# A two-layer decoder step in fp32: masks and key decay accumulated in PSUM, query decay left out, fox softmax and sample decays moved forward, keys multiplied in place, page numbers read ahead

**Profile.** The page is one execution under the profiler, slowest core; times in us unless marked ns, Lnnn a source line. Parts: engine busy times, 40 slices in busy tenths (PEclk is TensorE's granted clock), DMA queues, the critical chain, the costliest instruction groups (busy, mean ns, idle before and its releaser), DMA issues.

```text
span 1565.0 us, 27920 instructions
## 1 busy us (share of the span) xinstructions
PE 1331.5 (85%) x9968; PEld 1243.1 (79%) x9968; DVE 924.3 (59%) x1496; ACT 624.3 (40%) x1041; POOL 219.4 (14%) x176
## 2 busy tenths in 40 slices
PE   5999989978577479999979999798966757799998
PEld 4999979966465279999979999798754636699996
DVE  3666356485654755664466654555766555566633
ACT  4565453233100255654455644433220003465544
POOL 1000011023332320000010000200333321200000
PEclk9999999967687689999989999899576967899998
DMA  6565563453552244555645656453445513355553
GB/s 217 163 188 171 149 206 119 124 156 117 156 176 75 86 135 135 174 182 155 186 141 166 193 155 177 145 182 94 146 153 162 162 40 111 93 178 186 162 167 100
DMA packets 286118, 234.15 MB, mean 150 GB/s; under 512 B 19898, under 2 KB 282018, under 8 KB 286056
## 3 DMA queue, kind: packets, MB, share of 16 engines
q1 hardware_dynamic: 286056, 233.37, 49.0%
HBM read 228.65 MB, written 5.37 MB: 150 GB/s over the span
## 4 chain that ended last, share of the span: by engine, by line
PE 75%; DVE 17%; issue 3%; ACT 3%; DMA 1%; SPq 0%; DVEq 0%; POOL 0%; ACTq 0%; POOLq 0%
PE ps L1399 19%; PE ps L1400 19%; PE ps L1401 19%; PE ps L1598 2%; PE ps L1696 2%; DVE wlo L898 2%; DVE s L1122 2%; DVE nlo L945 2%; PE ps L1543 1%; PE ps L1695 1%; DVE yt L928 1%; PE ps L1546 1%; PE ps L1512 1%; PE ps L1686 1%; ACT whi L591 1%
## 5 line engine op out<-in xcount | busy, mean ns | idle before, releaser
L1399 PE MATMUL ps<-nhi,whi 128*128 128x264 f32 x1936 | 564.1, 291 | 52.4 <-DVE nlo L945 35.1
L898 DVE TENSOR_TENSOR wlo<-raw,whi 128x1024 fp32r<-128x1024 f32 (+2 forms) x376 | 394.6, 1091 | 281.6 <-ACT whi L591 281.3
L1400 PE MATMUL ps<-nlo,whi 128*128 128x264 f32 x1936 | 558.6, 289 | 0.0
L1401 PE MATMUL ps<-nhi,wlo 128*128 128x264 f32 x1936 | 557.3, 288 | 0.0
L1399 PEld LDWEIGHTS ps<-nhi,whi 128*128 128x128 f32 x1936 | 374.9, 194 | 59.3 <-DVE nlo L945 28.4
L591 ACT ACTIVATE whi<-raw 128x1024 fp32r<-128x1024 f32 (+2 forms) x376 | 336.8, 945 | 187.0 <-PE ps L1401 109.8
L1400 PEld LDWEIGHTS ps<-nlo,whi 128*128 128x128 f32 x1936 | 375.2, 194 | 0.2
L1401 PEld LDWEIGHTS ps<-nhi,wlo 128*128 128x128 f32 x1936 | 373.3, 193 | 0.0
L1399 PE MATMUL ps<-hhi,whi 128*128 128x264 f32 x704 | 201.5, 286 | 9.1 <-DVE hlo L915 9.1
L1401 PE MATMUL ps<-hhi,wlo 128*128 128x264 f32 x704 | 200.8, 285 | 0.0
L1400 PE MATMUL ps<-hlo,whi 128*128 128x264 f32 x704 | 200.4, 285 | 0.0
(11 more groups left out here) (326 smaller groups left out, 1475.5 us busy)
## 6 DMA issues: line engine op xcount, KB each, us to landing
raw<-in_ffn_gate_dram SPq DMA_DIRECT2D x44, 1024.0 KB, 5.4
raw<-in_ffn_up_dram SPq DMA_DIRECT2D x44, 1024.0 KB, 5.3
raw<-in_ffn_down_dram SPq DMA_DIRECT2D x64, 704.0 KB, 4.5
raw<-in_w_in_dram SPq DMA_DIRECT2D x24, 1024.0 KB, 5.7
kslot<-in_cache_fox_k_dram SPq DMA_DIRECT2D x128, 128.0 KB, 2.7
vslot<-in_cache_fox_v_dram SPq DMA_DIRECT2D x128, 128.0 KB, 2.4
raw<-in_w_out_dram SPq DMA_DIRECT2D x8, 1024.0 KB, 5.0
kslot<-in_state_swa_k_dram SPq DMA_DIRECT2D x32, 128.0 KB, 2.6
```

What stands on the lines that cost most here:

```text
L898: tt2(wlo[s][:, a:b], raw[s][:, a:b], whi[s][:, a:b].bitcast(F32), ALU.subtract).then_inc(S(f"w_lo{s}"), 1)
L1399: mm(out, wh, hi_, start=first, stop=False)
L1400: mm(out, wh, lo_, start=False, stop=False)
L1401: return mm(out, wl, hi_, start=False, stop=last)
```

**Old kernel.**

| what | value |
|---|---|
| median of 3 runs (lowest, highest) | 1567.1 us (1566.97, 1568.5) |
| profiled execution, its own time | 1566.79 us |
| its span | 1565.0 us |
| mean granted TensorE clock | 0.887 |
| PE, DVE, ACT, POOL busy | 85%, 59%, 40%, 14% |
| chain that ended last | PE 75%, DVE 17%, issue 3%, ACT 3%, DMA 1% |
| mixer of the first layer | from about 313 us to about 545 us of the span |
| VectorE's sum of a page product, 128 x 2048 (L1122) | 2.27 us |
| GpSimd's page product, 128 x 2048 (L865) | 4.52 us mean, 16 of them |
| a key tile's DMA, 128 KB (L446), issue to landing | 2.7 us median |

**Reference program.**

```
def fox_attend(q, k, v, cum_k, cum_q, q_pos):
    s = einsum('nqhd,nkhd->nhqk', q, k) * HEAD_DIM ** -0.5      # 4 heads of 64
    s = s + cum_q[..., :, None] - cum_k[..., None, :]            # cum = cumsum(log forget gate)
    s = where(k_pos[None, :] <= q_pos[:, None], s, -inf)
    return einsum('nhqk,nkhd->nqhd', softmax(s, axis=-1), v)
```

**Patch.** Masks are held in the constants times 8 (the square root of the head size) and accumulated in PSUM by a product with the identity; the scale 1/8 is applied inside ScalarE's exponential, which now reads PSUM. The query's decay is the same for a whole row of scores and is left out of the fox scores and, for the delta rule's matrix, subtracted by VectorE as a value per partition. The key's decay is one product of 384 columns per head. The order of the work changes on all engines.

```diff
-    put("swa_mask", np.where(times > 0, np.log(np.maximum(times, 1)), NEG))
-    put("fox_mask", np.where(dist >= 0, 0.0, NEG))
+    put("swa_mask", HD ** 0.5 * np.where(times > 0, np.log(np.maximum(times, 1)), NEG))
+    put("fox_mask", HD ** 0.5 * np.where(dist >= 0, 0.0, NEG))
@@ SyncE: a slot of keys is free once VectorE has summed it; keys 0 and 1 before w_in ends
                     def keys(b):
-                        read_pages(b)
                         if use:
-                            sp.wait_ge(S(f"k_used{i}"), V(f"k_used{i}", use))
+                            sp.wait_ge(S("s_red"), V("s_red", 2 * b - 2))
-                    for s in range(2):
-                        sp.wait_ge(S(f"mm_done{s}"), V(f"mm_done{s}", M0["wo"]))
-                    sp.wait_ge(S("slot_zero"), V("slot_zero", 4))
-                    keys(0)
-                    vals(0)
+                    sp.wait_ge(S("slot_zero"), V("slot_zero", 2))
+                    for b in range(2):
+                        read_pages(b)
+                        keys(b)
+                    for b in (2, 3):
+                        read_pages(b)
...
                     for b in range(2):
                         queries(b)
-                    keys(1)
-                    vals(1)
+                    sp.wait_ge(S("slot_ones"), V("slot_ones", 2))
+                    sp.wait_ge(S("slot_zero"), V("slot_zero", 4))
+                    for b in range(2):
+                        vals(b)
+                    for b in (4, 5):
+                        read_pages(b)
@@ ScalarE: softmax(0), probs_out(0) ahead of the SiLU of tok, conv and the GELU; dt_ after them
+                    softmax(0)
+                    probs_out(0)
...
-                                act.activation(sl, sl, ACT.Exp, bias=..., accum_out=...)
+                                act.activation(smx[:, h, sl], ps[:, h, sl], ACT.Exp, scale=HD ** -0.5, bias=..., accum_out=...)
@@ GpSimd
-                        if b:
-                            pool.wait_ge(S("s_red"), V("s_red", 2 * b))
-                        tt_(prod[:, 0:NPG, :], kslot[:, i, 0:NPG, :], q_bc..., ALU.mult)
-                        tt_(prod[:, NPG:NKT, :], kslot[:, i, NPG:NKT, :], q_bc..., ALU.mult)
+                        tt_(kslot[:, i, 0:NPG, :], kslot[:, i, 0:NPG, :], q_bc..., ALU.mult)
+                        tt_(kslot[:, i, NPG:NKT, :], kslot[:, i, NPG:NKT, :], q_bc..., ALU.mult)
@@ VectorE: decay rows, then row_max(0) after conv(4), before sample_add(0)
-                    ts(rows[:, 0, :], fr, 8.0, None, ALU.mult)
-                    ts(rows[:, 1, :], fr, -8.0, None, ALU.mult)
-                    ts(rows[:, 2, :], gr, 1.0, None, ALU.mult)
-                    ts(rows[:, 3, :], gr, -1.0, None, ALU.mult).then_inc(S("rows"), 1)
-                    for t in range(3, NCT):
+                    ts(rows[:, 0:P], fr[:, 0:P], -8.0, None, ALU.mult)
+                    ts(rows[:, P:3 * P], fr, -8.0, None, ALU.mult)
+                    ts(rows[:, 3 * P:5 * P], gr, 1.0, None, ALU.mult).then_inc(S("rows"), 1)
+                    dve.wait_ge(S("dec_mm"), V("dec_mm", 1))
+                    dve.tensor_copy(bias[:, :, 0:NPG, :], ps[:, 6, 256:512]...)
+                    for t in (3, 4):
                         conv(t)
-                    tt2(dt_..., ps[:, 4:6, :]..., C("causal")..., ALU.add).then_inc(S("dt_masked"), 1)
-                    def masked(m, name):
+                    def row_max(m):
                         dve.wait_ge(S("scores"), V("scores", m + 1))
-                        ch(stt(smx, ps[:, 0:4, 0:384], HD ** -0.5, C(name)..., ALU.mult, ALU.add))
-                        red(small[:, 32:36], smx[:, :, 0:P], AX.X, ALU.max, negate=True)
-                        red(small[:, 36:40], smx[:, :, P:3 * P], AX.X, ALU.max, negate=True)
+                        red(small[:, 32:36], ps[:, 0:4, 0:P], AX.X, ALU.max, negate=True)
+                        ch(red(small[:, 36:40], ps[:, 0:4, P:3 * P], AX.X, ALU.max, negate=True))
+                        ts(small[:, 32:40], small[:, 32:40], HD ** -0.5, None, ALU.mult)
+                    row_max(0)
+                    for t in (5, 6):
+                        conv(t)
+                    probs_out(0)
+                    dve.wait_ge(S("gate_mm"), V("gate_mm", 3))
+                    for t in range(NT):
+                        for h in range(H):
+                            ins = stt(dt_[:, t, h * P:(h + 1) * P], ps[:, 6 + t, ...], cum[...], C("causal"), ALU.subtract, ALU.add)
@@ TensorE: page decays turned before the transposes of tok, their products after them, then the scores
-                            for c, qt, kt in ((0, 0, 0), (P, 1, 0), (2 * P, 1, 1)):
-                                ins = mm(o, qh[:, qt * P:qt * P + P], kh[:, kt * P:kt * P + P], start=True, stop=(m == 1))
-                                if m == 0:
-                                    mm(o, rows[:, 0, qt * P:qt * P + P], hr(h), start=False, stop=False)
-                                    ins = mm(o, hr(h), rows[:, 1, kt * P:kt * P + P], start=False, stop=True)
+                            if m == 0:
+                                mm(ps[:, h, 0:3 * P], ident, mask, start=True, stop=False)
+                            for a, b, qt in ((0, P, 0), (P, 3 * P, 1)):
+                                if m == 1:
+                                    mm(ps[:, h, a:b], ident, mask[:, a:b], start=True, stop=False)
+                                ins = mm(ps[:, h, a:b], qh[:, qt * P:qt * P + P], kh[:, 0:b - a], start=False, stop=(m == 1))
+                    scores(0, ...)                      # before the gate sums
...                                                     # gate sums, decay of the own keys, turned rows
+                    for h in range(H):
+                        ins = mm(ps[:, h, 0:3 * P], hr(h), rows[:, 0:3 * P], start=False, stop=True)
+                    ins.then_inc(S("scores"), 1)
                     for t in range(NT):
                         for h in range(H):
-                            mm(o, rows[:, 3, t * P:(t + 1) * P], hr(h), start=True, stop=False)
-                            ins = mm(o, hr(h), rows[:, 2, t * P:(t + 1) * P], start=False, stop=True)
+                            ins = mm(ps[:, 6 + t, ...], hr(h), rows[:, (3 + t) * P:(4 + t) * P], start=True, stop=True)
+                    turn_p(0)
+                    values(0, VB_)                      # then the transposes of the convolved tiles
```

More of the change, by code:

```diff
@@ L189, in build @@
         eg = place("eg", [P, 3, 8])
-        rows = place("rows", [4, 4, L])
+        rows = place("rows", [4, 5 * P])
         og = place("og", [P, D])
@@ L213, in build @@
         q_bc = scratch("q_bc", 1024, [P, 2, 512])
-        prod = scratch("prod", NKT * GW, [P, NKT, GW])
-        state = place("state", [P, 16, HD], at=cursor[0])
         dt_ = scratch("dt_", 1024, [P, 2, 512])
-        skp = place("skp", [P, 16, HD], at=cursor[0])
+        state = scratch("state", 16 * HD, [P, 16, HD])
+        skp = scratch("skp", 16 * HD, [P, 16, HD])
         at_ = scratch("at_", 1024, [P, 2, 512])
@@ L265, in build @@
         sqt = ptr[:, 0:2, :].rearrange("p a n -> p (a n)")
+        lfs = otok[:, 1, 512:768]
+        own_lf = otok[0:B, 1, 768:1024]
         cv = place("cv", [96, 9, HD])
@@ L482, in _ @@
                     sp.wait_ge(S("q_pre"), V("q_pre", 32))
+                    for s in range(2):
+                        sp.wait_ge(S(f"mm_done{s}"), V(f"mm_done{s}", M0["wo"]))
                     for b in range(2):
                         queries(b)
-                    keys(1)
-                    vals(1)
+                    sp.wait_ge(S("slot_ones"), V("slot_ones", 2))
[4 more added lines that the diff above has]
+                        read_pages(b)
                     sp.dma_start(o["gdn_conv_prompt"][0, l], tok[P - 3:P, 1, QC:QC + 768]).then_inc(st, 16)
@@ L529, in _ @@
                         vals(b)
+                    for b in (6, 7):
+                        read_pages(b)
                     for b in (6, 7):
@@ L692, in _, with softmax, probs_out @@
                     act.activation(eg[:, 2, :], eg[:, 2, :], ACT.Exp).then_inc(S("gate_act"), 1)
-                    act.wait_ge(S("dt_masked"), V("dt_masked", 1))
-                    act.activation(dt_[:, :, :], dt_[:, :, :], ACT.Exp).then_inc(S("gate_act"), 1)
+                    def softmax(m):
+                        act.wait_ge(S("row_max"), V("row_max", m + 1))
+                        for h in range(H):
+                            for t in range(NT):
+                                sl = slice(0, P) if t == 0 else slice(P, 3 * P)
+                                act.activation(smx[:, h, sl], ps[:, h, sl], ACT.Exp, scale=HD ** -0.5, bias=small[:, 32 + 4 * t + h:33 + 4 * t + h],
+                                               accum_out=small[:, 40 + 4 * t + h:41 + 4 * t + h]).then_inc(S("p_exp"), 1)
+                    def probs_out(m):
```

(132 more changed lines are left out.)

33 lines of the change are left out of this document (11 added, 22 removed).

**Forecast.** VectorE's waits (16.1 us) plus its 1.76 us masking pass bounded the gain at about 18 us per layer; extra costs left 13 us, window masks net 11.5 us, 23 us in two layers: 1544 us, range 1528 to 1560 us.

**Outcome.** Change in run time: +1.3%.

| what | before | after |
|---|---|---|
| median | 1567.03 us | 1587.81 us |
| ratio of after to before, 95% interval | | 1.0127 [1.0111, 1.0144] |
| profiled execution, its own time / span | 1566.79 / 1565.0 us | 1586.9 / 1585.1 us |
| mean granted TensorE clock | 0.887 | 0.884 |
| PE, DVE, ACT, POOL busy, us | 1331.5, 924.3, 624.3, 219.4 | 1334.0, 936.4, 623.4, 219.9 |

The kernel lost 20.8 us where 23 us less was forecast. The engines' totals hardly move (the largest difference is VectorE's 12.1 us); the time is lost in the order and the waits. The mixer, from the first transpose of tok to the first product with w_out, took 230.9 us in the first layer and 231.4 us in the second; now it takes 244.1 and 239.6 us. That is 21.4 us more in both; the rest of the kernel kept its time within 1.3 us.

A forecast was written before the change was run, and what follows sets the result against it.

The forecast's parts named there:

- the price of the window masks: Window attention in the mixer: 12 mask blocks at 0.2 to 0.43 us, about 3.5 us, less VectorE's 1.76 us pass.
- the in-place products: Key products written in place, with early page numbers: should add little, as VectorE rarely waits for keys.
- the lead of 13 us per layer: Mixer: gain bounded at about 18 us by VectorE's queue, less about 1 us for decay-matrix pieces and 4 us for waits.
- The fox scores would be complete about 20 us earlier: Mixer: only key decays, 5.2 us, remain between decay rows and row maxima, so the maxima come about 20 us earlier.
- 4 us for new waits, behind ScalarE: Mixer: allowance of 4 us per layer for new waits behind the shifted ScalarE work.
- The path named for a slower kernel: Key slots reloaded too late expose about 11 us in both pairs of both layers: about 1585 us; chance of slower 0.06.

**Why the prediction was wrong.**

The forecast was 1544 us (1528 to 1560); the kernel took 1587.8 us, against 1567.0 us before. Three terms failed: the price of the window masks, the in-place products, and the lead of 13 us per layer.

- **The fox scores would be complete about 20 us earlier: held.** The sum was that key decays alone, 5.2 us, would stay between the decay rows and the row maxima. They took 5.50 us, and the scores were complete 22.5 us earlier in the mixer of the first layer.
- **VectorE's own queue would leave 13 us per layer: failed in size, and in what takes the rest.** The sum allowed 4 us for new waits, behind ScalarE. The window scores began 9.2 us earlier, and what took the lead was GpSimd: a VectorE scale of 128 x 8 numbers, 0.17 us when free, stood for 9.25 us behind its products. Putting GpSimd's old wait back did not return this. The scale then took 3.04 us, but VectorE waited 3.9 us for a product and 2.5 us for a maximum of GpSimd, and the window scores began no earlier. Nor did the lead last: with both causes named below taken out, the whole kernel gained 5.5 us in two layers, where 13 us per layer had been put down. (The terms as written add up to 11.3 us per layer and not 11.5; that changes nothing.)
- **The window masks would cost about 3.5 us per layer, less VectorE's pass of 1.76 us: failed in size.** The price was taken by the column, 12 blocks at 0.2 to 0.43 us. The window scores went from 1.92 to 15.1 us. At one and the same full clock a score product of 128 columns took 0.16 us among its like (12 in 1.92 us) and 0.41 us, from its start to the next, when mask products of 128 rows stood between them, and the masks took as much again: 8.3 us in the kernel before with only this part added. In the changed kernel the granted clock there was 0.50 instead of 1.00, and it took 15.1 us. With the mask back on VectorE's pass the scores took 3.06 us, still at half clock. With the same mask columns in front of all score products the stretch took 6.2 us, at a mean granted clock of 0.71. The price of alternating stood in the trace of the kernel before, in the fox scores at half clock, where each 64-row product is followed by two of 4 rows. The first two take 0.72 us each for 128 columns; only the third, behind its like, takes the 0.43 us that was used as the price:

```profile
341.19 0.72 PE ps L1543 x2
341.91 0.72 PE ps L1546 x2
342.63 0.43 PE ps L1547 x2
```

- **In-place products would "add little": failed, and by the single runs this is the larger cause.** The reason given, that VectorE rarely waits for keys, was true, but it looked for a wait. The old wait of GpSimd for VectorE's sum kept two samples' products 8 to 10 us apart; without it 12.5 us of products run as one block, four times in a layer, and VectorE's passes stand beside them (5.60 us instead of 1.22 us for one of the delta rule's). The kernel before showed such a hold-up too: a convolution pass of 0.48 us stood for 6.64 us beside one sample's products. Added alone to the kernel before, it cost 19.8 us; of the 8.7 us that its start matrix came later in the first mixer, 5.9 us were held-up passes and 2.8 us TensorE products at a granted clock of 0.59 instead of 0.85. Taken out of the changed kernel, it gave back 13.0 us.
- **The path named for a slower kernel, key slots reloaded too late, did not come about.** VectorE never waited by a semaphore for GpSimd or for a key transfer in the first mixer after the change; its longest single wait in the list of waits (us in total, times, longest) is the one for the window scores:

```profile
DVE small L1122 <- PE ps L1563: 15.2, 1, 15.2
```

The main cause of the measured outcome is thus double: products of GpSimd in unbroken pairs that block VectorE, and window masks between window scores. Both are shown alone on the kernel before (+19.8 us, and +14.2 us with an interval of 8 to 20 us), and both together taken out of the changed kernel give 26.3 us back and leave 1561.5 us, 0.34% under the kernel before (ratio 0.9966 [0.9946, 0.9986]). That last number is the forward move together with GpSimd's old wait: a gain, but of 5.5 us in two layers. VectorE waits 6.8 us for GpSimd in its first mixer (3.9 and 2.9 us), which it did not in the kernel before, so what the forward move would give without this is not shown. In that kernel the window scores are complete 7.7 us earlier in the first layer, and the mixer ends 3.0 us earlier; 2.7 us of the difference is one VectorE pass that now meets a GpSimd product (4.45 us instead of 1.74 us). Where the other 2 us go was not followed.

The Trainium skill's page "TensorE: Matmul & The Clock Gate", section "Part 3: Packing small matmuls — row/col tiling", has products of few rows run at the same time when they lie in different parts of the array. The trace agrees as far as it goes: the heads of the window scores alternate between the lower and the upper 64 rows, and a product took 0.16 us among its like against 0.41 us between 128-row products at the same clock. How much of this is concurrency and how much the exposed weight loads, no run here tells apart.

Left open is what lowered the clock. Before, the 10 us ahead of the window scores were granted 0.93, with TensorE busy for 7.59 us; after, they were granted 0.67, with 5.04 us. No run changed that alone. It isn't a matter of the masks, since the clock was 0.50 with the mask on VectorE too.

**What to carry to other kernels.**

Before a wait between two engines is removed, or work is moved ahead of the one that it waits for, look at what else it orders: a helper engine that was forced to pause leaves gaps in which its neighbour runs free, and its busy time (here the same 220 us before and after) says nothing of that. Price an added matmul in its place among others, by its start-to-start time at the clock of that stretch, and not by its columns; if it must be added, put all of its kind together and off the path. A part that looks harmless hides behind another, so test each alone on the kernel before and take each out of the kernel after.

**What the runs showed of the hardware.**

- A VectorE instruction of 128 x 8 numbers stood for 9.24 us while four GpSimd products ran back to back, and ended with the fourth: it wasn't let in between them. With one sample's products it stood for 3.04 us, to the end of the second. A convolution pass (SCALAR_TENSOR_TENSOR) stood for 6.64 us instead of 0.48 us beside one sample's two products. Passes of the TENSOR_TENSOR kind were let in wherever they were held up: L1301 ended 1.1 us after the first product, and GpSimd's next one took 2.78 us instead of 1.79 us. A scale was let in now and then: the one for the window scores, of the same shape, took 0.54 us in the changed kernel (from 390.69 us) and ended with the product that ran from 386.70 to 391.20 us, the next product right behind it. What decides this is not shown.
- A VectorE reduction of 128 x 512 from SBUF kept its 0.69 us beside a running GpSimd product, where a pass with two SBUF inputs went from 1.22 to 5.60 us. In the run with the window mask back on VectorE, a product of GpSimd ran from 385.42 to 387.66 us:

```profile
386.04 0.69 DVE L1235 TENSOR_REDUCE small<-kb_n 128x8 f32<-128x512 f32 x1
```

- The fp32 products of 64 rows by 128 columns took 0.16 us each in a row and 0.41 us between 128-row products, both at a granted clock of 1.00.
